# x added in PSUM by a product with the identity in the last expert group, and the norms behind it read from PSUM

### What is the reference?

```python
def rmsnorm(x, g):
    return x * rsqrt(mean(x * x, -1) + 1e-6) * g

# end of the first block
y = hier_moe(h, ...)                  # each token: sum of its two experts' silu(h Wg) * (h Wu) @ Wd, weighted
x = x + g2 * y
x = rmsnorm(x, final_g)               # the first block's result
# start of the second block
gate, up = split(rmsnorm(x, ffn1_norm_g) @ ffn1_w_in)
x = x + 0.5 * ((silu(gate) * up) @ ffn1_w_out)
xn = rmsnorm(x, mix_norm_g)           # the mixer's input; the mixer has its convolution weights as columns
```

### Which lines change?

In the last group x is multiplied with the identity into banks 0 to 3 in place of the first dummies, and the combination adds onto it in PSUM, so VectorE no longer adds. VectorE multiplies the banks with the first gain into x; ScalarE takes the first squares from PSUM, the second from x. The second tile's steps are ordered anew around the first weight split, and the remainders of hT go by halves. The scaling of x, the copy of the columns and the split of the small weight go into the first steps of FFN1, and the columns' transpose behind FFN1's first gate product, in bank 4.

```diff
@@ -137,7 +137,7 @@
             plan.use(("down", n, i), bank=4 + i)
 
     transposes(2)
-    plan.use(("cols",))
+    plan.use(("cols",), bank=4)
     ffn(0)
     plan.turn = 0
     transposes(3)
@@ -867,7 +867,7 @@
                         pool.wait_ge(z_a, h - 2 + 1)
                         keep_causal(diag(att_a[:, (h - 2) % 4, :]), z_am)
 
-            pool.wait_ge(x_ready, NT)
+            pool.wait_ge(xg_s, NT + 1)
             g.memset(wifp.bitcast(FP32), 0.0).then_inc(wif_zero, 1)
 
             for h in range(MH):
@@ -926,15 +926,21 @@
 
             def two_norms():
 
+                def squares(dst, src, total):
+                    return a.activation(dst, src, ACT.Square, scale=D ** -0.5, accum_out=total)
+
                 for tt in range(NT):
-                    act.wait_ge(x_ready, tt + 1)
-                    a.activation(squares_of[:, tt, :], x[:, tt, :], ACT.Square, scale=D ** -0.5,
-                                 accum_out=ss[:, 2, tt, 0:1]).then_inc(ss_ready, 1)
-                for tt in range(NT):
-                    act.wait_ge(xg_s, tt + 1)
-                    act.wait_ge(ss_ready, tt + 1)
-                    chain.link(a.activation(squares_of[:, tt, :], hn[:, tt, :], ACT.Square, scale=D ** -0.5,
-                                            accum_out=ss[:, 3, tt, 0:1]))
+                    if tt == 0:
+                        for half in range(2):
+                            act.wait_ge(xg_s, half + 1)
+                            squares(part_of(squares_of, 0, half), psum[:, half, :],
+                                    ss[:, 3, 0, 1:2] if half else ss[:, 2, 0, 0:1]).then_inc(ss_ready, 1)
+                    else:
+                        act.wait_ge(xg_s, NT + 1)
+                        squares(squares_of[:, 1, :].rearrange("p (a n) -> p a n", a=2), psum[:, 2:4, :],
+                                ss[:, 2, 1, 0:1]).then_inc(ss_ready, 1)
+                    act.wait_ge(ss_ready, tt + 2)
+                    chain.link(squares(squares_of[:, tt, :], x[:, tt, :], ss[:, 3, tt, 0:1]))
                     act.wait_ge(var_s, tt + 1)
                     a.activation(rs[:, 3, tt:tt + 1], ss[:, 3, tt, 0:1], ACT.Sqrt, scale=rs[:, 2, tt:tt + 1],
                                  bias=eps[:, 0:1]).then_inc(rs_ready, 1)
@@ -1159,13 +1165,24 @@
                      .then_inc(act_h, 1)
 
                 base = at_b["in", n, 0]
-                a.preload_act_table_set("silu_and_others")
+                def beside(j):
+                    if n == j == 0:
+                        b = await_full(act, ("cols",))
+                        emptied(a.activation(cols, b[:, 0:84], ACT.Copy), ("cols",))
+                    elif n == 0 and j == 1:
+                        act.wait_ge(if_s, 48)
+                        act.wait_ge(wif_zero, 1)
+                        a.activation(wifh, wif, ACT.Copy).then_inc(wif_s, 1)
+
+                if n:
+                    a.preload_act_table_set("silu_and_others")
                 step(base)
                 if n == 0:
-                    act.wait_ge(x_ready, 2 * NT)
+                    a.preload_act_table_set("silu_and_others")
+                    act.wait_ge(xg_s, NT + 1)
                     act.dma_start(gain0, row(mix_norm_g[0])).then_inc(gain_in[4], 16)
                 for j in range(n_in):
-                    step(base + j + 1, lambda: silu(j), lambda: high(j - 1) if j else None)
+                    step(base + j + 1, lambda: silu(j), lambda: high(j - 1) if j else None, lambda: beside(j))
                 high(n_in - 1)
                 for j in range(1, n_out - 2):
                     step(base + n_in + j)
@@ -1176,11 +1193,6 @@
             for tt, half in order_of(2):
                 high_of_hT(2, tt, half)
             split_first(1)
-            b = await_full(act, ("cols",))
-            emptied(a.activation(cols, b[:, 0:84], ACT.Copy), ("cols",))
-            act.wait_ge(if_s, 48)
-            act.wait_ge(wif_zero, 1)
-            a.activation(wifh, wif, ACT.Copy).then_inc(wif_s, 1)
             act.dma_start(gain1, row(head_g[0])).then_inc(gain_in[5], 16)
             ffn(0)
             mix0 = at_b["mix", "v", 0]
@@ -1616,13 +1628,13 @@
                 for half in range(2):
                     sl = slice(NB * half, NB * half + NB)
                     v.tensor_tensor(m_y[:, sl], psum[:, 6 + half, :], g2b[:, sl], ALU.mult).then_inc(S.y, 1)
+                if final:
+                    return
                 for tt in range(NT):
                     for half in range(2):
                         dve.wait_ge(S.c_full, 2 * NT * it + (2 * tt + half + 1))
                         part = x[:, tt, NB * half:NB * half + NB]
                         last = v.tensor_tensor(part, part, psum[:, 2 * tt + half, :], ALU.add)
-                    if final and tt == 0:
-                        last.then_inc(x_ready, 1)
                 last.then_inc(S.acc, 1)
                 dve.wait_ge(S.acc, it + 2)
 
@@ -1644,7 +1656,6 @@
             dve.end_ifs()
             dve.sem_inc(over_done, 1)
             expert_steps(NEG - 1, NEG - 1, main, NEG)
-            dve.sem_inc(x_ready, 1)
             dve.wait_ge(gain_in[2], 16)
 
             given = [0]
@@ -1710,10 +1721,19 @@
                     v.tensor_tensor(actTl[:, 2 * j:2 * j + 2, :], by_k(prod[:, j % 2, :], 2),
                                     actTh[:, 2 * j:2 * j + 2, :].bitcast(FP32), ALU.subtract).then_inc(rest_s, 1)
 
+                def beside(j):
+                    if n:
+                        return
+                    if j < NT:
+                        v.tensor_scalar(x[:, j, :], x[:, j, :], ss[:, 2, j, 1:2], None, ALU.mult).then_inc(x_ready, 1)
+                    elif j == NT:
+                        dve.wait_ge(wif_s, 1)
+                        v.tensor_tensor(wifl, wif, wifh.bitcast(FP32), ALU.subtract).then_inc(wif_s, 1)
+
                 base = at_b["in", n, 0]
                 step(base)
                 for j in range(n_in):
-                    step(base + j + 1, lambda: product(j), lambda: rest(j - 1) if j else None)
+                    step(base + j + 1, lambda: product(j), lambda: rest(j - 1) if j else None, lambda: beside(j))
                 rest(n_in - 1)
                 for j in range(1, n_out - 2):
                     step(base + n_in + j)
@@ -1727,33 +1747,56 @@
                 emptied(v.scalar_tensor_tensor(part, b, 0.5, part, ALU.mult, ALU.add), name)
 
 
-            for tt in range(NT):
-                v.tensor_tensor(hn[:, tt, :], x[:, tt, :], gain0, ALU.mult).then_inc(xg_s, 1)
-            for tt in range(NT):
-                dve.wait_ge(ss_ready, tt + 1)
-                link(v.tensor_scalar(rs[:, 2, tt:tt + 1], ss[:, 2, tt, 0:1], RMS_EPS, None, ALU.add))
+            def by_halves(flat):
+                return flat.rearrange("p (a n) -> p a n", a=2)
+
+            def times_gain(tt):
+
+                if tt == 0:
+                    for half in range(2):
+                        dve.wait_ge(main.c_full, 2 * NT * (NEG - 1) + (half + 1))
+                        v.tensor_tensor(part_of(x, 0, half), psum[:, half, :], gain0[:, NB * half:NB * half + NB],
+                                        ALU.mult).then_inc(xg_s, 1)
+                else:
+                    dve.wait_ge(main.c_full, 2 * NT * NEG)
+                    v.tensor_tensor(by_halves(x[:, 1, :]), psum[:, 2:4, :], by_halves(gain0), ALU.mult).then_inc(xg_s, 1)
+
+            def inverse_mean(tt):
+
+                dve.wait_ge(ss_ready, tt + 2)
+                if tt == 0:
+                    link(v.scalar_tensor_tensor(rs[:, 2, 0:1], ss[:, 2, 0, 0:1], RMS_EPS, ss[:, 3, 0, 1:2],
+                                                ALU.add, ALU.add))
+                else:
+                    link(v.tensor_scalar(rs[:, 2, 1:2], ss[:, 2, 1, 0:1], RMS_EPS, None, ALU.add))
                 v.reciprocal(rs[:, 2, tt:tt + 1], rs[:, 2, tt:tt + 1]).then_inc(var_s, 1)
-            split_first(0)
-            dve.wait_ge(gain_in[3], 16)
-            for tt in range(NT):
+
+            def twice_normed(tt):
+
                 dve.wait_ge(rs_ready, root_count(3, tt))
                 link(v.reciprocal(rs[:, 3, tt:tt + 1], rs[:, 3, tt:tt + 1]))
                 dve.wait_ge(root_s2, tt + 1)
                 link(v.tensor_tensor(rs[:, 3, tt:tt + 1], rs[:, 3, tt:tt + 1], ss[:, 2, tt, 1:2], ALU.mult))
                 for half in range(2):
-                    v.scalar_tensor_tensor(part_of(hn, tt, half), part_of(hn, tt, half), rs[:, 3, tt:tt + 1],
+                    v.scalar_tensor_tensor(part_of(hn, tt, half), part_of(x, tt, half), rs[:, 3, tt:tt + 1],
                                            gain1[:, NB * half:NB * half + NB], ALU.mult, ALU.mult).then_inc(hn_ready, 1)
-            for tt, half in order_of(2):
-                rest_of_hT(2, tt, half)
+
+            dve.wait_ge(gain_in[3], 16)
+            times_gain(0)
+            inverse_mean(0)
+            times_gain(1)
```

(40 more changed lines are left out.)

### What did one profiled run look like?

The page is one execution under the profiler, slowest core; times in us unless marked ns, Lnnn a source line. Parts: engine busy times, 40 slices in busy tenths (PEclk is TensorE's granted clock), DMA queues, the critical chain, the costliest instruction groups (busy, mean ns, idle before and its releaser), DMA issues.

```text
span 1256.7 us, 16281 instructions
## 1 busy us (share of the span) xinstructions
PE 1061.3 (84%) x7144; PEld 802.8 (64%) x7144; DVE 515.7 (41%) x613; ACT 402.4 (32%) x484; POOL 39.6 (3%) x69
## 2 busy tenths in 40 slices
PE   6999999565656473738689999999999999999998
PEld 3996693212212131313389999889988878999986
DVE  3544641111202020202084545366844886554543
ACT  1535731000000000000064443355554535534432
POOL 1001200000000000000000000000000220000000
PEclk9999999887878786969899999999999999999999
DMA  9997799999999999999976555456454356555520
GB/s 366 307 373 268 302 387 378 426 428 429 426 428 429 426 427 430 426 426 418 402 253 200 183 202 188 137 203 233 143 193 142 128 199 218 160 176 202 195 108 33
DMA packets 111777, 358.15 MB, mean 285 GB/s; under 512 B 8388, under 2 KB 56152, under 8 KB 97368
## 3 DMA queue, kind: packets, MB, share of 16 engines
q1 hardware_dynamic: 110072, 353.63, 72.9%
q10 hardware_dynamic: 1632, 3.45, 0.9%
HBM read 356.01 MB, written 1.05 MB: 284 GB/s over the span
## 4 chain that ended last, share of the span: by engine, by line
PE 69%; DMA 23%; DVE 4%; ACT 2%; SPq 1%; issue 1%; POOL 0%; DVEq 0%; ACTq 0%
PE psum L2061 17%; PE psum L2062 17%; PE psum L2063 17%; DMA spare<-in_moe_w_down_dram 7%; DMA ring<-in_moe_w_down_dram 5%; DMA spare<-in_moe_w_gate_dram 5%; PE psum L2348 4%; PE psum L2382 3%; DMA spare<-in_moe_w_up_dram 2%; DMA ring<-in_moe_w_up_dram 2%; DMA ring<-in_ada_w_dram 2%; PE psum L2335 2%; PE psum L2295 1%; PE psum L2390 1%; PE psum L2113 1%
## 5 line engine op out<-in xcount | busy, mean ns | idle before, releaser
L1657 DVE TENSOR_TENSOR wl<-ring,wh 128x2048 fp32r<-128x2048 f32 x99 | 227.1, 2302 | 223.2 <-ACT wh L1115 223.0
L1115 ACT ACTIVATE wh<-ring 128x2048 fp32r<-128x2048 f32 x99 | 189.2, 1916 | 283.7 <-PE psum L2063 282.5
L2061 PE MATMUL psum<-hTh,wh 128*128 128x256 f32 x800 | 226.2, 283 | 0.0
L2062 PE MATMUL psum<-hTl,wh 128*128 128x256 f32 x800 | 225.9, 282 | 0.0
L2063 PE MATMUL psum<-hTh,wl 128*128 128x256 f32 x800 | 225.6, 282 | 0.0
L2348 PE MATMUL psum<-ring,m_xT 128*32 128x512 f32 x448 | 98.5, 668 | 66.3 <-DMA spare<-in_moe_w_up_dram 50.8
L2061 PEld LDWEIGHTS psum<-hTh,wh 128*128 128x128 f32 x800 | 152.5, 191 | 0.1
L2063 PEld LDWEIGHTS psum<-hTh,wl 128*128 128x128 f32 x800 | 152.5, 191 | 0.0
L2062 PEld LDWEIGHTS psum<-hTl,wh 128*128 128x128 f32 x800 | 152.5, 191 | 0.0
L2348 PEld LDWEIGHTS psum<-ring,m_xT 128*32 128x32 f32 x448 | 26.0, 121 | 120.4 <-issue 116.9
L1612 DVE TENSOR_TENSOR m_h<-m_sg,psum 128x512 f32<-128x512 f32 x8 | 8.2, 1028 | 212.7 <-PE psum L2348 175.8
(11 more groups left out here) (364 smaller groups left out, 1637.2 us busy)
## 6 DMA issues: line engine op xcount, KB each, us to landing
ring<-in_ffn_w_in_dram SPq DMA_DIRECT2D x44, 1024.0 KB, 7.7
ring<-in_moe_w_down_dram SPq DMA_DIRECT2D x16, 2048.0 KB, 33.1
ring<-in_w_mix_in_dram SPq DMA_DIRECT2D x32, 1024.0 KB, 6.7
ring<-in_moe_w_gate_dram SPq DMA_DIRECT2D x15, 2048.0 KB, 29.2
ring<-in_moe_w_up_dram SPq DMA_DIRECT2D x13, 2048.0 KB, 30.0
ring<-in_ada_w_dram SPq DMA_DIRECT2D x24, 1024.0 KB, 12.2
spare<-in_moe_w_up_dram SPq DMA_DIRECT2D x11, 2048.0 KB, 31.4
ring<-in_ffn_w_out_dram SPq DMA_DIRECT2D x20, 1024.0 KB, 6.1
```

The lines of the kernel that those rows point to most:

```text
L1115: a.activation(dst, src, ACT.Copy).then_inc(split_h, 1)
L1657: v.tensor_tensor(split_half(h, wl), raw_half(h), split_half(h, wh).bitcast(FP32), ALU.subtract)\
L2061: t.matmul(dst, sh, mh, start=first, stop=False, skip_group_check=True)
L2062: t.matmul(dst, sh, ml, start=False, stop=False, skip_group_check=True)
```

### How fast was the old version?

| | |
|---|---|
| measured time, median of 3 | 1258.97 us (1254.94 to 1259.24) |
| the profiled execution's own time | 1258.49 us |
| its span in the profile | 1256.7 us |
| mean granted TensorE clock | 0.933 |
| TensorE busy | 1061.3 us, 84% |
| VectorE busy | 515.7 us, 41% |
| ScalarE busy | 402.4 us, 32% |
| mean DMA rate | 285 GB/s |

### Faster or slower?

The kernel needs nearly the same time, 0.29% less.

The changed kernel takes 1253.41 us (median of 10 runs, 1252.51 to 1254.80), the kernel before 1257.53 us (1254.94 to 1259.24) beside it: a ratio of 0.9971, 95% interval 0.9963 to 0.9979, so 2.6 to 4.7 us less. The forecast was 1256.5 us, 2.5 us less, in a range from 1252 to 1260.

A forecast was written before the change was run, and what follows sets the result against it. TensorE was taken to be on the path on both sides of 12.1 us of successive vector, scalar and TensorE steps before FFN1. The terms 0.4 + 0.9 + 1.5 - 0.3 give 2.5 us less: 1256.5 us, from 1252 to 1260.

The forecast's parts named there:

- The added products in front: Last down product: four identity products replace dummies, ending 1.5 us behind first down rows' release; combination ends some 0.8 us later.
- The second tile's norms: Between combination and FFN1: norms start on banks as they fill; tile 1 gains 1.2 us, 0.4 after the delay.
- The transposes: Before FFN1: TensorE idles less, so transposes run in about 0.6 us each, not 1.12; 0.9 us for two.
- The work moved behind FFN1's first product: Copy of the columns and second half's remainder no longer stand before FFN1's first product: 1.5 us saved.
- the columns' transpose inside FFN1: Inside FFN1, the moved columns' transpose costs some 0.3 us back.
- The rival: Clock stays at half for first FFN1 products, VectorE's later splits run behind: some 1266 us; slower given 0.03.

### Why the direction was right and the forecast gain too small

**The main cause.** The gain is the shorter way from the combination to FFN1: 15.80 us before, 11.61 us after, and TensorE, full from there on (54.00 of 54.00 us from 646 to 700), passes it on. Three parts make the 4.19 us. The norms that start on PSUM, with the second tile's steps in their new order, bring 1.95 us: with the late work put back in front of FFN1 in the changed kernel the way was 12.77 us, against 14.72 us in the kernel before with a full clock. The late work (columns, small weight, scaling of x) and the order of hT's remainders by halves bring 1.16 us: 12.77 against 11.61. The two were not run apart: the order by halves stood in both kernels, but where the columns' copy set FFN1's start it could gain nothing. By an estimate from the trace it holds some 0.7 us of the 1.16, as it lets one remainder of 0.68 us less stand before the first product. The clock brings 1.08 us: in the kernel before TensorE waited 1.96 us for the first tile and then transposed the second at half speed; with eight more dummies in that wait the way fell from 15.80 to 14.72 us, with nothing else changed (a second execution of the kernel before took 15.97 us). Each of these ways is read from a single execution. The times of the kernels with a part of the gain alone are 1.0 to 1.5 us below the kernel before; with intervals 2 to 3 us wide they can't tell the parts apart.

**The added products in front.** Forecast: the identity products end 1.5 us behind the first down rows, the later wait for the last rows swallows half, and 0.8 us stay. The mechanism is right: in all three kernels with these products and 18 dummies behind them, the stretch of the last down product, from its start to the combination, takes 15.89 or 15.90 us, set by TensorE. But four executions without them took 15.15, 15.27, 15.85 and 15.87 us, as the weight rows came. The cost is therefore 0 to 0.75 us, 0.62 in the pair; the 0.8 took the rows of one execution for fixed.

**The second tile's norms.** Forecast: 1.2 us sooner, 2 for the first tile. This term was mis-sized: it was 1.95 us (12.00 us from the combination's start to the last normed half before, 10.05 after), and 3.33 for the first tile (10.28 against 6.95). The first weight split does stand ahead of the second tile, as forecast, and starts hardly sooner: 7.36 us behind the combination's start before, 7.13 after, which gives 0.23 us. What the forecast overlooked is what stands between the split and the second tile on VectorE. Before, it was the first tile's normed halves (636.47 to 637.88 us): from the split's start to the second tile's halves 3.23 us passed. After, the first tile comes 3.33 us sooner and its halves fit in ahead of the split (633.54 to 634.95, the split from 635.13): 1.51 us pass, 1.72 less. The second tile's factor is ready (635.83) before the split ends (636.34), so it does not hold VectorE up. The new order was not run without the norms on PSUM; in the kernel before the first tile's factor came at 635.38 us, when the split had begun at 634.96, so ahead of the split VectorE would have had to wait for it.

**The transposes.** Forecast: 0.9 us, because TensorE idles less and its clock stays full (two groups at 1.12 us and not 0.6 would make 1.04; the forecast wrote 0.9). The changed kernel's clock is full there, and filling the wait alone, in the kernel before, gave 1.08 us. The reason holds less strictly than it was put: with only the late work moved TensorE idled the same 1.96 us and the clock stayed full.

**The work moved behind FFN1's first product.** Forecast: 1.5 us, less 0.3 for the columns' transpose inside FFN1. Measured: 1.16 us, and for the transpose 0.11 us (the products around it start 0.35 us apart over a distance that otherwise takes 0.24). What remains is 1.05 us, near the 1.2. The forecast had no rows for the 1.5 and the 0.3, so that is in part luck.

**The sum.** Forecast: 0.4 + 0.9 + 1.5 - 0.3 = 2.5 us. Its 0.4 is the 1.2 for the second tile less the 0.8 in front. Measured in the same terms: -0.62 + 1.95 + 1.08 + 1.16 - 0.11 = 3.46 us. The step that failed is the size of the norms' term, 0.75 us of the 0.96 that are missing; the small misses of the others (0.18, 0.18 and -0.15) cancel in part. The measured ratio allows 2.6 to 4.7 us. The forecast time is 3.1 us above the measured one also because it counted from 1258.97 us, the median of three runs; the median of ten is 1257.53 us.

**The rival.** Forecast as the way to a slower kernel, at some 1266 us: the clock stays at half for FFN1's first products, and VectorE's splits run behind. It did not come, because the shorter norms leave no gap behind the dummies: the first transposes start at 635.56 us, while the last dummies are still ending. With the 16 dummies taken out of the changed kernel it came: TensorE waited 2.19 us, transposed in 1.11 us and not 0.66, ran FFN1's first products at half clock, and the kernel took 1254.83 us where the changed kernel took 1253.41 us. So the rival is real, but the measured price is 1.4 us, part of which may be the fall in the mixer that this kernel's profiled execution has as well, and the kernel stays faster than the one before (ratio 0.9982). The forecast gave no working for its 1266 us, and no run comes near them.

**What stays open.** 1.5 us of the difference between the first two profiles lie far behind the change: 613.30 us from FFN1's start to the end before, 611.79 after. They belong to a fall of the clock in the mixer, told below. It was there in both executions of the kernel before and in three of the variants, and not in the changed kernel and two others. Of the five with it one has the norms on PSUM and two have the late work moved; of the three without it one has the late work in front, so neither part alone decides it. Such a fall can also differ between two executions of one kernel: from 584 to 586 us, ahead of all that was changed, the granted clock was 1.00 in one execution of the kernel before and 0.50 in the other. Whether the change makes the fall in the mixer rarer was not settled.

### What carries over to other kernels?

Where three engines follow one another between two stages that TensorE fills, look for what can start on the accumulator while it fills, and for what stands in front of the next stage without being needed by it: here 1.95 and 1.16 us, and they add up. See whether dummies ahead of a wait reach to its end: here 16 left 1.96 us open, which cost 1.08 us in the kernel before, and 24 left 0.17; with only the late work moved the same 1.96 us cost nothing, so look at the granted clock behind the wait. Work added to an engine that waits for transfers isn't free just because it waits; read from more than one execution how long it waits.

### What did the runs show of the hardware?

TensorE's clock does not follow from the wait alone. Behind the same 1.96 us without work it was at its half level in both executions of the kernel before (0.63 and 0.52 of full speed from 638 to 642 us in the first), and full in the kernel in which only the late work had moved. The Trainium skill, "TensorE: Matmul & The Clock Gate", section "What's actually happening", says of the rise to the full clock that its point varies with the run. Here a fall varies in the same way: from 584 to 586 us the two executions of the kernel before, the same program, were granted 1.00 and 0.50.

The clock also falls without any gap. In the mixer products with four rows (small, pick) follow one another for 2 us, and in five of eight executions between 3 and 4 us at 1.2 GHz come within 1.5 us behind them, with TensorE counted as busy throughout. That these products cause it was not tested; in three executions the clock stayed full behind them. Timeline and busy time by stage of the changed kernel without the 16 dummies, where it fell:

```profile
891.56 1.99 PE L2609 MATMUL psum<-small,pick 4*128 4x256 f32 x8
```

```profile
892.00:894.00 2.00, 2.00 (x13) 1.72 (x12) 0.81 (x2) 2.00 (x3) 0.00 (x0) 0.91 0.23 30
894.00:896.00 2.00, 2.00 (x7) 1.71 (x7) 2.00 (x2) 1.46 (x4) 0.00 (x0) 0.50 0.95 342
```

And the changed kernel, with the same products at 891.10 us, where it did not:

```profile
885.00:895.00 10.00, 10.00 (x74) 9.30 (x73) 8.70 (x14) 6.92 (x8) 0.00 (x0) 1.00 0.35 113
895.00:900.00 5.00, 5.00 (x24) 4.14 (x23) 4.93 (x13) 0.75 (x2) 0.00 (x0) 1.00 0.83 317
```

The scaling of x became cheaper on its way into FFN1: 1.28 us per tile as a product with the factor and the gain, 0.75 us with the factor alone, since x already holds the gain. The operation's own rows, before and after (duration min/median/max in ns):

```profile
L1750 DVE SCALAR_TENSOR_TENSOR x<-x,ss,gain x2: 1278/1279/1280, 644.1 to 645.3; 128x1024 f32<-128x1024 f32 x2
```

```profile
L1728 DVE TENSOR_SCALAR x<-x,ss x2: 747/750/754, 656.5 to 668.6; 128x1024 f32<-128x1024 f32 x2
```

The Trainium skill, "VectorE: DVE Perf Modes", section "Mode 2×_2P — use both read ports for one tensor", says that an fp32 operation that reads one tensor, in SBUF, can run at twice the rate, and one that reads two tensors cannot. These rows agree (1.7 times as fast). It is off the path here.
